# The second channel tile of a 31-tap convolution, moved from VectorE to GpSimd as products and sums

## The diff under test

The long convolution's second tile is no longer made by VectorE. GpSimd makes its first tap with a product and the bias, and each of the other 30 taps as a product into a scratch tile (an unused part of M0) and a sum into the accumulator. The first tile stays on VectorE. The leave key of the mixer's scratch tiles now includes the last tap of the second tile.

```diff
-    def conv(self, acc, src, taps, pad, bias, key, *free):
+    def conv(self, acc, src, taps, pad, bias, key, *free, on_pool=None):
...
-            self.p_tap(k, acc[:, lo:hi], src[:, lo + s:hi + s], f(j), bias, last is None,
-                       (key, free) if last is None else last)
+            step = self.p_tap_pool if on_pool else self.p_tap
+            step(k, acc[:, lo:hi], src[:, lo + s:hi + s], f(j), bias, last is None,
+                 (key, free) if last is None else last, on_pool and on_pool[:, lo:hi])
...
-                                  vec("cc_conv_b", l * 2 + i), u, yf))
+                                  vec("cc_conv_b", l * 2 + i), u, yf, menter, on_pool=M0[:, 7, :] if i else None))
...
-            self.m_leave(done[0], r, keys)
+            self.m_leave(done[0], r, keys, last[1])
...
+    def p_tap_pool(self, k, o, i, tap, bias, first, after, q):
+        pool = self.s["pool"]
+        for f in flat(after):
+            self.hold.wait_ge(*self.at(f))
+        if first:
+            self.e.tensor_scalar(o, i, tap, bias, ALU.mult, ALU.add).then_inc(pool, self.tag("pool", k))
+        else:
+            self.e.tensor_scalar(q, i, tap, None, ALU.mult).then_inc(pool, self.tag("pool", f"{k}.q"))
+            self.hold.wait_ge(*self.own("pool"))
+            self.e.tensor_tensor(o, o, q, ALU.add).then_inc(pool, self.tag("pool", k))
...
-    def p_tap(self, k, o, i, tap, bias, first, after):
+    def p_tap(self, k, o, i, tap, bias, first, after, q):
```

More of the change, by code:

```diff
@@ L386 @@
     p_rope = p_turn4 = p_score = p_exps = p_norm = p_turn = p_value = nothing
-    p_tap = p_sigmoid = p_cc_norm = p_silu_ln = nothing
+    p_tap = p_tap_pool = p_sigmoid = p_cc_norm = p_silu_ln = nothing
     p_root_ahead = nothing
```

## The program it belongs to

```python
D_CC = 256; CC_WIDTH = 31
def hybrid_mixer(x, w_in, ...):
    z = x @ w_in
    sc_b, sc_c, sc_h, q, k, v, cc_a, cc_gate = jnp.split(z, IN_OFFSETS, axis=-1)
    y_sc = sc_b * depthwise_conv(sc_c * sc_h, sc_conv_w)          # 3 taps
    ...                                                           # rope, windowed attention -> y_att
    u = cc_a * jax.nn.sigmoid(cc_gate)
    u = depthwise_conv(u, cc_conv_w) + cc_conv_b                  # 31 taps
    y_cc = jax.nn.silu(layer_norm(u, cc_ln_g, cc_ln_b))
    return jnp.concatenate([y_sc, y_att, y_cc], axis=-1) @ w_out

for l in range(2):
    x = layer_norm(ALPHA * x + 0.5 * swiglu(x, ...), ...)
    x = layer_norm(ALPHA * x + hybrid_mixer(x, ...), ...)
    x = layer_norm(ALPHA * x + 0.5 * swiglu(x, ...), ...)
```

## The kernel as it stood

| what | before |
|---|---|
| median of 3 runs | 3438.07 us (3436.26 to 3443.74) |
| span of the profiled execution | 3433.0 us |
| TensorE matmul busy | 3345.7 us, 97% |
| VectorE busy | 1783.2 us, 52% |
| ScalarE busy | 1340.6 us, 39% |
| GpSimd busy | 62.8 us, 2%, 65 instructions |
| chain that ended last | TensorE 82%, VectorE 10%, ScalarE 6% |
| VectorE tap (line 2345), long convolution, both layers | 120 instructions, median 740 ns |
| busy from 440 to 520 us (first layer's mixer) | TensorE 65.7 us, VectorE 69.4 us of 80 |

### Profiler output for the unedited kernel

How to read it: one execution, slowest core, us unless ns; L and a number is a source line. 1 busy time by engine, 2 the same in 40 slices (tenths; PEclk the granted TensorE clock), 3 DMA queues, 4 the chain that set the end, 5 groups by cost and what they waited for, 6 DMA issues and landing times.

```text
span 3433.0 us, 38143 instructions
## 1 busy us (share of the span) xinstructions
PE 3345.7 (97%) x15584; PEld 2742.5 (80%) x15584; DVE 1783.2 (52%) x2728; ACT 1340.6 (39%) x2144; POOL 62.8 (2%) x65
## 2 busy tenths in 40 slices
PE   9999989999999999899999999999999989999999
PEld 7888767888888887678888788777888778778887
DVE  4333785533363337855433775647444765655443
ACT  3222555322242225553322554434322565434332
POOL 0000100000000001000000000000000000000000
PEclk9999999999999999999999999999999999999999
DMA  5332311333333333123333333222333313223332
GB/s 159 98 98 88 85 50 56 105 98 98 93 90 100 94 91 87 47 59 105 108 95 92 92 92 105 86 59 80 104 95 96 86 56 98 69 62 105 98 98 68
DMA packets 604286, 304.10 MB, mean 89 GB/s; under 512 B 43600, under 2 KB 601808, under 8 KB 603984
## 3 DMA queue, kind: packets, MB, share of 16 engines
q1 hardware_dynamic: 604112, 301.66, 30.7%
HBM read 299.52 MB, written 2.10 MB: 88 GB/s over the span
## 4 chain that ended last, share of the span: by engine, by line
PE 82%; DVE 10%; ACT 6%; issue 1%; DMA 0%; SPq 0%; DVEq 0%; ACTq 0%
PE ps L1762 26%; PE ps L1763 25%; PE ps L1770 25%; DVE Y L2345 1%; DVE wl L2170 1%; DVE tmp L2179 1%; ACT wh L1944 1%; PE ps L1778 1%; PE ps L1929 1%; PE ps L1913 1%; ACT tmp L2021 1%; PE ps L1831 1%; ACT tmp L2014 1%; DVE HLa L2174 0%; ACT HHa L1950 0%
## 5 line engine op out<-in xcount | busy, mean ns | idle before, releaser
L1770 PE MATMUL ps<-XL,wh 128*128 128x512 f32 (+1 forms) x2856 | 1059.5, 381 | 0.5 <-DVE XL L2246 0.5
L1762 PE MATMUL ps<-XH,wh 128*128 128x512 f32 (+1 forms) x2624 | 1044.2, 399 | 15.3 <-DVE wl L2170 6.6
L1763 PE MATMUL ps<-XH,wl 128*128 128x512 f32 (+1 forms) x2624 | 1016.8, 388 | 0.0
L2170 DVE TENSOR_TENSOR wl<-raw,wh 128x1024 fp32r<-128x1024 f32 (+1 forms) x565 | 681.8, 1210 | 536.0 <-ACT wh L1944 535.4
L1944 ACT ACTIVATE wh<-raw 128x1024 fp32r<-128x1024 f32 (+1 forms) x565 | 585.3, 1039 | 566.6 <-PE ps L1770 537.0
L1770 PEld LDWEIGHTS ps<-XL,wh 128*128 128x128 f32 x2856 | 537.1, 188 | 104.7 <-DVE XL L2246 1.1
L1762 PEld LDWEIGHTS ps<-XH,wh 128*128 128x128 f32 x2624 | 494.2, 188 | 132.7 <-issue 14.7
L1763 PEld LDWEIGHTS ps<-XH,wl 128*128 128x128 f32 x2624 | 494.3, 188 | 99.5 <-issue 3.3
L1762 PE MATMUL ps<-HHa,wh 128*128 128x512 f32 x1088 | 428.2, 394 | 5.8 <-DVE HLa L2174 5.8
L1763 PE MATMUL ps<-HHa,wl 128*128 128x512 f32 x1088 | 423.7, 389 | 0.0
L1770 PE MATMUL ps<-HLa,wh 128*128 128x512 f32 x1088 | 407.9, 389 | 0.0
(11 more groups left out here) (333 smaller groups left out, 3066.5 us busy)
## 6 DMA issues: line engine op xcount, KB each, us to landing
raw<-in_ffn_w_gu SPq DMA_DIRECT2D x176, 512.0 KB, 3.8
raw<-in_w_ff SPq DMA_DIRECT2D x128, 512.0 KB, 4.1
raw<-in_ffn_w_down SPq DMA_DIRECT2D x64, 512.0 KB, 3.9
raw<-in_w_xkv SPq DMA_DIRECT2D x32, 512.0 KB, 3.9
raw<-in_ev_w_in SPq DMA_DIRECT2D x25, 512.0 KB, 3.9
raw<-in_ffn_w_down SPq DMA_DIRECT2D x32, 384.0 KB, 3.4
raw<-in_w_in SPq DMA_DIRECT2D x24, 512.0 KB, 3.9
raw<-in_w_out SPq DMA_DIRECT2D x64, 128.0 KB, 2.7
```

Source lines behind the costliest of these rows:

```text
L1762: e.matmul(bank[:, c], t.wh[u % SPL][:, k, :], h[:, c], start=first, stop=False, skip_group_check=True)
L1763: e.matmul(bank[:, c], t.wl[u % SPL][:, k, :], h[:, c], start=False, stop=False, skip_group_check=True)
L1770: m = e.matmul(bank[:, 0:n], t.wh[u % SPL][:, k, :], l, start=False, stop=last, skip_group_check=True)
L2170: self.e.tensor_tensor(wl, raw, f32(wh), ALU.subtract).then_inc(self.s["lo"], self.tag("lo", f"lo.{i}"))
```

## Measured

The edit cost 2.0% of the run time.

The kernel after the change takes 3507.95 us (median of 4 runs, 3506.26 to 3509.38) against 3437.33 us for the kernel before beside it: a ratio of 1.0202, 95% interval 1.0189 to 1.0214, or 70.6 us more. The profiled execution has a span of 3504.8 us, 71.8 us above that of before (3433.0).

The account below looks back on a forecast made before the run. TensorE was taken to bound the kernel, held up in order by the convolution's last finisher; column sums 19 us later per layer, 38 us in two layers, gave 3476 us, between 3446 and 3515.

Parts of the forecast that it names:

- the column sums stand in TensorE's program ahead of further work: Mixer: TensorE runs in order, so whoever finishes the convolution last delays later projections; second column sums began at 519.46 us before.
- the price of GpSimd's product: Second tile's taps on GpSimd: product 0.76 us, sum 1.30, tap 2.1 to 2.2; 31 taps about 67 us undisturbed.
- The turn-taking between VectorE and GpSimd: Long convolution: some 25 VectorE instructions, 0.55 to 1.1 us each, push GpSimd back 14 to 25 us, to about 535.
- the 19 us a layer that the sum gave: Second column sums in each mixer: predicted to move from 519 to about 538 us, with TensorE idle meanwhile.
- The wide upper end of the range: Whole kernel: the predicted time of 3476 us was allowed to reach 3515 us.
- VectorE's relief from 22 us of taps a layer: VectorE in each layer: losing 31 taps of about 0.73 us frees some 22 us, eaten by its own waiting.
- The strongest way to the other side: GpSimd not held back, taps end by 515 us, small waits shorten 4 us a layer: 3430 us; faster given 0.08.

## Review

### Why the prediction was right, and which terms were off

The main cause of the 70.6 us: GpSimd needs 99.0 us for a tile's 31 taps where 63.9 us passed before the change from the tile's input to its last tap, and TensorE, which runs its program in order, stands idle for 39.2 us at the column sums of that tile in each of the two layers, against about 2 before. This is shown three ways. The first matmul of the output projection comes 36.1 us later in the first layer and 71.7 us later in the second, and the spans of the two profiles differ by 71.8. With 15 of GpSimd's 31 taps left out the wait is 1.7 us and the kernel takes 3430.6 us, a ratio of 0.9983 (0.9973 to 0.9992) to the kernel before. With a copy in place of each product GpSimd ends 24.6 us earlier in the first layer, and the kernel takes 3456.2 us, still 20 us above the kernel before.

Point by point:

- That the column sums stand in TensorE's program ahead of further work, so that the engine that ends the convolution last sets the time, was right. With 14 of VectorE's own taps left out, TensorE came to the column sums 4.9 us earlier, waited 41.4 us, and the kernel still took 3505.1 us.
- The failed term of the sum is the price of GpSimd's product, taken from its copy (0.76 us). It takes 1.56 us beside an idle VectorE. A tap is 3.0 us, not 2.1 to 2.2, and 31 taps are 91 us undisturbed, not 67: 24 us a layer were missing. With a copy in place of each product, which took 0.60 us, the kernel was 51.7 us faster, about what this term was worth in both layers (48 us).
- The turn-taking between VectorE and GpSimd (a VectorE instruction with two SBUF inputs and a GpSimd instruction wait for each other) was right as a mechanism and too large as a term. The prediction gave GpSimd 14 to 25 us of delay a layer; it was 8 (99.0 less 91), and about 12 with the cheaper copy. The estimate charged each of some 25 VectorE instructions with 0.55 to 1.1 us of delay, but a GpSimd product that met a VectorE tap mostly took 1.84 to 1.88 us instead of 1.56, 0.3 us more, and leaving out 14 taps of VectorE brought GpSimd only 2 us. Single meetings with a weight split (1.2 us on VectorE) cost more: a product took up to 2.9 us.
- The two errors had opposite signs, and one covers part of the other. 67 us and 18 of turn-taking made 85; the run measured 91 and 8. That is 14 us a layer more, and most of the gap between the 19 us a layer that the sum gave and the 36 measured. The wide upper end of the range took it in, partly by luck: it was there for more turn-taking, and the extra time came from the product.
- That VectorE's relief from 22 us of taps a layer is eaten by its own waiting was half right. VectorE lost 45.5 us of work and its busy time fell by 22.4, so half was eaten. The rest brought TensorE to the first column sums at 513.1 instead of 516.0 us, and with 15 of GpSimd's taps left out the whole kernel was 5 to 6 us faster than before. The strongest way to the other side gave 4 us a layer, 8 in all, if GpSimd ended by 515; it ended at 549.1.
- Two smaller things add to this. After GpSimd's last tap 4.1 us pass until TensorE starts, where the sum had about 3, because ScalarE and VectorE have waited in their own order too. And, not in the sum at all, after the wait TensorE runs slowly: the granted clock was 0.50 from 520 to 560 us, its lower level of 1.2 GHz, and the first matmuls of 512 columns took 0.63 us instead of 0.39. From the second column sums to the output projection the first layer lost another 2.3 us (36.1 less the 33.8 by which those sums moved).

### What to carry to other kernels

Price an operation on another engine by a row of the same operation; a copy is no row for a product, and an error of 0.8 us in a step that runs 30 times in a dependent chain is 24 us. When work moves from a busy engine to an idle one, ask first when the idle one will be done and who stands in order behind it, and only then what the busy one gains. Here GpSimd ended before TensorE needed the tile with 16 taps and not with 31. But the other 15 were then made by nobody: whether a split in which VectorE makes them beats the kernel before, no run shows, and none moved the column sums to a later place in TensorE's program.

### What the runs showed of the hardware

On GpSimd, float32, 128 by 497 elements, beside an idle VectorE: a copy took 0.60 us, a sum of two tiles 1.23 us, a product with a constant 1.46 us and a product with a weight for each partition 1.54 us. So an operation with one tile as input was dearer than a sum of two. The Trainium skill, page "GPSIMD Engine Reference", section "Engine selection", says that operations with one input run at roughly line rate there, and those with two about twice as slow as on VectorE. For the sum of two tiles of 128 by 512 the traces agree (1.30 us on GpSimd, 0.69 on VectorE). For the product they do not: a product with bias of that size took 1.59 us on GpSimd and 0.54 on VectorE.
